# Moving the pool branch of a fused decoder layer from the per-tile front to the start of the merge stage

### What does this kernel compute?

```
h      = rmsnorm(x, g_mix)
proj   = h @ w_in      # columns: q latents 256 | kv latents 128 | rope key 32 | pool channels 512 | gates 2 x 1024
y_attn = mla_branch(q_lat, kv_lat, k_rope_in, ...) @ w_attn_out
y_pool = pool_branch(pool_in, w_pool, pool_scale) @ w_pool_out
x      = x + (sigmoid(g_a) * y_attn + sigmoid(g_p) * y_pool) @ w_o
x      = x + moe(rmsnorm(x), ...)        # top 4 of 32 experts
x      = x + sigmoid(rmsnorm(x) @ w_ple_gate) * (p @ w_ple)

def pool_branch(u, w_pool, pool_scale):  # u: S x 512, four groups of 128 channels
    # group g: mean over the trailing 2, 4, 8 or 16 tokens (fewer at the start), less u itself,
    # then a 128 x 128 product of its own, then a scale for each channel
    pooled = stack(means) - u
    return einsum('bsgc,gcd->bsgd', pooled, w_pool).reshape(B, S, 512) * pool_scale
```

### What does the change do?

The front makes no pool channels any more; PE, ACT and DVE lose `pool_channels`, `mix`, `keep_u`, `keep_mix` and `windows` there, and their orders are rearranged (a tile's transposes now stand ahead of the heads of two tiles before). Each tile's rope key has a place of its own, so the latents no longer wait for the rotation. The four weight blocks of the pool channels are loaded in the front behind the token tiles into a place that lasts until the merge. When the merge begins, GpSimd makes four sums of these weights, PE makes the channels of all tokens as seven block products of eight 512-column matmuls each, ACT and DVE combine them, and DVE makes the window sums over all 1024 tokens, group by group. The gate products of the second column block go ahead of the mixing product and of the first column's branch outputs; the loop is turned round accordingly. The core of the diff:

```diff
--- before.py
+++ after.py
@@ -169,6 +169,15 @@
+        PAD = POOL_WINDOWS[-1]
+        w_u = view(arena_a, KA * S, G, D)
...
+        HG = G // 2
+        u_quarters = [w_u[:, g:g + HG, k:k + D // 2] for g in (0, HG) for k in (0, D // 2)]
+        ut1, ut2, ut4 = (view(arena_w, 6144 + 1024 * j, HG, D // 2) for j in range(3))
+        w_u_here, mix_here, pool_w_sums = (top.enter_context(nc.semaphore(n)) for n in ("w_u_here", "mix_here", "pool_w_sums"))
...
@@ -518,66 +509,21 @@
...
-                        for n in range(T - 1):
-                            if n != 1:
-                                turn(n)
-                            if n:
-                                pool_channels(n - 1, (0, 1))
+                        turn(0)
+                        latents(0)
+                        for n in range(1, T - 1):
                             latents(n)
-                            if n:
-                                turn_latents(n - 1)
-                                pool_channels(n - 1, (2, 3))
-                                if n >= 2:
-                                    mix(n - 2)
-                                heads(n - 1)
-                        turn(T - 1)
-                        pool_channels(T - 2, (0,))
+                            turn_latents(n - 1)
+                            turn(n + 1)
+                            heads(n - 1)
                         latents(T - 1)
                         turn_latents(T - 2)
-                        pool_channels(T - 2, (1,))
-                        heads(T - 2)
-                        turn_latents(T - 1)
-                        pool_channels(T - 2, (2, 3))
-                        pe.wait_ge(biases_here, 32)
-                        pe.wait_ge(sem("mixed"), T - 3)
-                        for j in range(n_bias):
-                            t = pe.transpose((BL, MIX)[j // 4][:, (j % 4) * P:(j % 4 + 1) * P], b_rows[:, j, :], ident[:, :])
-                        t.then_inc(sem("bias_psum"), 1)
-                        heads(T - 1)
-                        pool_channels(T - 1, (0, 1, 2, 3))
-                        pe.wait_ge(sem("bias_dn"), 1)
-                        mix(T - 3)
 
...
@@ -589,18 +535,25 @@
...
-                        gates(0, 0)
-                        mix(T - 2)
+                        gates(0, 0, range(0, 2))
+                        heads(T - 2)
+                        turn_latents(T - 1)
+                        pe.wait_ge(biases_here, 32)
+                        for j in range(n_bias):
+                            t = pe.transpose((BL, TP1)[j // 4][:, (j % 4) * P:(j % 4 + 1) * P], b_rows[:, j, :], ident[:, :])
+                        t.then_inc(sem("bias_psum"), 1)
+                        heads(T - 1)
+                        gates(0, 0, range(2, K))
                         gates(1, 0)
+                        gates(0, 1, range(0, 2))
                         pe.wait_ge(sem("head_here"), 2)
                         turn_quarter(pe, 0, 0, 0)
                         turn_quarter(pe, 0, 0, 1)
-                        gates(0, 1, range(0, KH))
+                        gates(0, 1, range(2, 5))
                         for j in (2, 3):
                             pe.wait_ge(att("qk_kept"), j - 1)
                             turn_quarter(pe, 0, 0, j)
-                        gates(0, 1, range(KH, K))
...
@@ -817,59 +742,27 @@
...
                         scale(0)
-                        for n in range(T):
-                            if n != 1:
-                                turn(n)
-                            if n == 0:
-                                scale(1)
-                                turn(1)
-                                angles()
+                        turn(0)
+                        scale(1)
+                        turn(1)
+                        angles()
+                        latent(0)
+                        scale(2)
+                        for n in range(1, T):
                             if n >= 2:
                                 heads(n - 2)
-                            if 0 < n < T - 1:
-                                scale(n + 1)
-                            if 2 <= n < T - 1:
-                                windows(n - 2)
-                            if n:
-                                latent_turned(n - 1)
+                            if 2 < n + 2 < T:
+                                scale(n + 2)
+                            latent_turned(n - 1)
+                            if n + 1 < T:
+                                turn(n + 1)
                             latent(n)
+                        heads(T - 2)
                         latent_turned(T - 1)
-                        heads(T - 2)
                         dve.wait_ge(sem("bias_psum"), 1)
-                        dve.tensor_copy(bias_dn[:, :], MIX[:, 0:E * K]).then_inc(sem("bias_dn"), 1)
-                        windows(T - 3)
+                        dve.tensor_copy(bias_dn[:, :], TP1[:, 0:E * K]).then_inc(sem("bias_dn"), 1)
                         heads(T - 1)
-                        windows(T - 2)
-                        windows(T - 1)
                         dve.wait_ge(sem("rotated"), T + 2)
...
@@ -1178,21 +1086,57 @@
...
+                        def channels(j, w, src, start=True, stop=True):
+                            for g in range(HG):
+                                for k in range(KH):
+                                    m = pe.matmul(pairs[j][:, g * BANK:(g + 1) * BANK], w[:, g, k * P:(k + 1) * P], src[:, k, :],
+                                                  start=(start and k == 0), stop=(stop and k == KH - 1), skip_group_check=True)
+                            m.then_inc(sem("u_prod"), 1)
+
+                        def mix():
+                            pe.wait_ge(mix_here, 32)
+                            pe.wait_ge(sem("u_sums"), 5)
+                            for i, (g, n) in enumerate(MIX_ORDER):
+                                if n == 0:
+                                    pe.wait_ge(sem("pooled"), i // 2 + 1)
+                                if i >= 4:
+                                    pe.wait_ge(sem("mixed"), i - 3)
+                                pe.matmul(MIX[i % 4][:, :], w_mix[:, g, :], u_all[:, g, PAD + n * BANK:PAD + (n + 1) * BANK],
+                                          start=True, stop=True).then_inc(sem("mix_psum"), 1)
+
+                        def y_single(w, first=False):
...
+                        channels(0, u11, a11, stop=False)
+                        pe.wait_ge(sem("u_kept"), 1)
+                        channels(0, u21, a12, start=False)
+                        pe.wait_ge(pool_w_sums, 4)
+                        pe.wait_ge(sem("halves"), 3)
+                        channels(3, u12, s3, stop=False)
+                        channels(1, ut1, s1, stop=False)
+                        channels(2, ut2, s2)
+                        pe.wait_ge(sem("halves"), 4)
+                        pe.wait_ge(sem("u_kept"), 3)
+                        channels(1, u22, s4, start=False)
+                        pe.wait_ge(sem("u_sums"), 1)
+                        channels(3, ut4, a22, start=False)
+                        pe.wait_ge(sem("u_sums"), 2)
+                        gates(1, 1)
+                        mix()
                         pe.wait_ge(wy_here, 32)
-                        y_single(wy_first)
+                        y_single(wy_first, first=True)
                         with pe.Fori(0, last_pair) as i:
-                            gates(2 * i + 1, 1)
                             y_pair(i, 0)
                             gates(2 * i + 2, 0)
                             y_pair(i, 1)
-                        gates(K - 1, 1)
+                            gates(2 * i + 3, 1)
...
@@ -1238,12 +1183,23 @@
...
+                        act.wait_ge(sem("u_prod"), 1)
+                        act.activation(u_first, both_banks(0), ACT.Copy).then_inc(sem("u_kept"), 1)
+                        act.wait_ge(sem("u_prod"), 2)
+                        act.activation(u_block(0, 0), both_banks(0), ACT.Copy).then_inc(sem("u_kept"), 1)
+                        act.wait_ge(sem("u_prod"), 4)
+                        act.activation(u_block(1, 1), both_banks(1), ACT.Copy).then_inc(sem("u_kept"), 1)
+                        gates(1, 1, 9, None)
+                        act.wait_ge(mix_here, 32)
+                        for i, (g, n) in enumerate(MIX_ORDER):
+                            act.wait_ge(sem("mix_psum"), i + 1)
+                            act.activation(mixedT[:, g, n * BANK:(n + 1) * BANK], MIX[i % 4][:, :], ACT.Copy, scale=scale_c[:, g:g + 1]
+                                           ).then_inc(sem("mixed"), 1)
                         with act.Fori(0, last_pair) as i:
-                            gates(2 * i + 1, 1, 18 * i + 9, 4 * i + 2)
                             y_first(i, 0)
                             gates(2 * i + 2, 0, 18 * i + 15, 4 * i + 2)
```

(114 more changed lines are left out.)

143 lines of the change are left out of this document (45 added, 98 removed).

### What does the profiler show before the change?

One profiled execution on the slowest core, in us unless ns is written; L12 is line 12 of the kernel. 1 busy time (PEld: TensorE's weight loads), 2 busy tenths in 40 slices (PEclk: granted clock), 3 DMA queues, 4 the chain that ended last, 5 costly groups with the idle time before them and its releaser, 6 DMA issues. The chain is left out here.

```text
span 2394.3 us, 45765 instructions
## 1 busy us (share of the span) xinstructions
PE 2344.3 (98%) x15644; PEld 1601.4 (67%) x15644; DVE 1390.8 (58%) x2549; ACT 473.5 (20%) x1174; POOL 453.3 (19%) x613
## 2 busy tenths in 40 slices
PE   8999999999998999999999999999999999999998
PEld 6775664444444888888888888887656555565544
DVE  4665776322456554455545554555767767676686
ACT  3434552011022100000000000000321212122242
POOL 2451102322434211011111111111010111101150
PEclk9999999999999899999999999999999999999999
DMA  5000002110352898887888888888999999999471
GB/s 152 27 18 10 1 0 66 40 48 26 103 178 88 281 355 311 288 306 278 287 310 298 290 296 321 313 301 302 343 333 348 341 343 348 336 350 331 172 261 74
DMA packets 255930, 531.32 MB, mean 222 GB/s; under 512 B 18869, under 2 KB 68933, under 8 KB 255846
## 3 DMA queue, kind: packets, MB, share of 16 engines
q1 hardware_dynamic: 223198, 472.05, 55.5%
q0 software_dynamic: 17440, 38.97, 5.3%
q10 hardware_dynamic: 15208, 19.14, 2.2%
HBM read 498.24 MB, written 31.87 MB: 221 GB/s over the span
## 5 line engine op out<-in xcount | busy, mean ns | idle before, releaser
L2088 PEld LDWEIGHTS banks<-arena_a,arena_w 128*128 128x128 f32 x4608 | 565.9, 191 | 7.9 <-issue 6.5
L2088 PE MATMUL banks<-arena_a,arena_w 128*128 128x144 f32 (+7 forms) x4608 | 569.8, 287 | 1.0 <-ACT arena_a L2260 1.0
L2141 PE MATMUL banks<-arena_w,arena_a 128*64 128x256 f32 x2688 | 298.6, 380 | 3.0 <-DVE arena_a L2422 1.7
L2141 PEld LDWEIGHTS banks<-arena_w,arena_a 128*64 128x64 f32 x2688 | 193.3, 137 | 107.2 <-issue 14.1
L2522 DVE TENSOR_SCALAR arena_m<-banks,arena_m 128x160 f32<-128x160 f32 x144 | 55.2, 384 | 315.5 <-PE banks L2088 315.0
L1458 POOL DMA_DIRECT2D arena_m<-slot_tokens x32 | 18.8, 586 | 1032.5 <-issue 1032.5
L2315 ACT ACTIVATE arena_m<-arena_m 128x160 f32<-128x160 f32 x144 | 48.5, 337 | 788.7 <-DVE arena_m L2522 477.7
L2096 PE MATMUL banks<-arena_w,arena_a 128*64 128x256 f32 x1728 | 197.5, 381 | 0.0
L2197 PE MATMUL banks<-arena_w,arena_a 128*128 128x512 f32 x448 | 194.6, 592 | 0.0
L2096 PEld LDWEIGHTS banks<-arena_w,arena_a 128*64 128x64 f32 x1728 | 120.9, 137 | 67.6 <-issue 10.4
L2197 PEld LDWEIGHTS banks<-arena_w,arena_a 128*128 128x128 f32 x448 | 84.0, 190 | 100.4 <-issue 100.4
(11 more groups left out here) (459 smaller groups left out, 3592.5 us busy)
## 6 DMA issues: line engine op xcount, KB each, us to landing
arena_w<-in_w_gate_up_dram SPq DMA_DIRECT2D x128, 2048.0 KB, 12.7
arena_w<-in_w_down_dram SPq DMA_DIRECT2D x32, 4096.0 KB, 15.1
expert_rows<-arena_a ACTq DMA_DIRECT2D x104, 128.0 KB, 8.8
arena_a<-in_x_dram SPq DMA_DIRECT2D x16, 512.0 KB, 6.0
arena_w<-in_w_in_dram SPq DMA_DIRECT2D x16, 512.0 KB, 5.4
arena_a<-in_b_down_dram SPq DMA_DIRECT2D x14, 512.0 KB, 15.6
expert_rows<-arena_a ACTq DMA_DIRECT2D x28, 192.0 KB
arena_a<-in_b_down_dram SPq DMA_DIRECT2D x72, 64.0 KB, 13.4
```

The source lines that it names most:

```text
L2088: m = pe.matmul(GU[f % 3][:, to:to + width], w[c][:, k, at:at + P], xT[:, k, 0:width], start=(k == 0), stop=(k == K - 1), skip_group_check ...
L2141: m = pe.matmul(at[h * TH:(h + 1) * TH, :], x[:, k, :], w[:, k, h * QB:(h + 1) * QB], start=(start and k == 0), stop=(stop and k == KH - 1 ...
```

### What were the times without the change?

| what | value |
|---|---|
| time, median of three runs | 2396.76 us |
| the profiled execution | 2395.9 us, span 2394.3 us |
| PE busy | 2344.3 us (98%) |
| DVE, ACT, POOL busy | 1390.8, 473.5, 453.3 us |
| granted TensorE clock, mean | 0.995 |
| first 377 us (front and attention): PE busy | 359.63 us |
| 377 to 646 us (merge): PE busy | 268.42 us |
| 39 to 134 us (front, tiles in full swing): PE, DVE, POOL busy | 94.18, 67.06, 43.59 us |

### What happened to the run time?

Slower: a run takes 0.59% more time than it did.

The kernel with the change took 2412.16 us (median of five runs) against 2395.45 us before in the same series. The ratio is 1.0059, 95% interval 1.0043 to 1.0075: slower by about 14 us. The ratio leaves out one run of 5635.27 us at a mean granted clock of 0.42, which the median of the five counts; the other four lie between 2405.95 and 2412.59 us. The same kernel measured again in a later series took 2402.7 against 2390.26 us, ratio 1.0056 (1.0039 to 1.0074).

A forecast was written before the change was run, and what follows sets the result against it. TensorE was taken to bound both the front's middle and the merge. Its work falls 9 us, new idle time adds 18 us: 9 us slower, 2405 us, range 2395 to 2414 us.

The forecast's parts named there:

- the new idle time: Front and merge: waits opened because the pool channels no longer fill TensorE's time; about 20 us, less 2 us, so 18 us.
- TensorE's work: Front and merge: 57 us of pool channels removed, 48 us of block products added; work falls by 9 us.
- the small mixing products: A wash: eight times about 0.9 us before, eight matmuls of 0.86 us after.
- The front's middle tiles: Five middle tiles: VectorE norms heads and scales next tokens before taking the turned latents; 1.2 us a tile, 6 us.
- The front's start: Second latents wait for the norm of the first, about 3.5 us, plus 1 us before the next transposes.
- 2 us of seams: Seams that close, taken off the roughly 20 us of new idle time; no place given.
- The front's end: Last head chain exposed: two of 10.5 us in succession, only 13.8 us of gate products behind the last heads; 4 us.
- The merge: New waits in the merge: a copy 1.3 us, VectorE's windows 1 us, the first branch pair 3 us.
- the copy between the first products: Merge: a copy between the first two block products costs 1.3 us.
- the windows ahead of the gate sums: Merge: VectorE's windows run into the gate sums, 1 us.
- the first branch pair: Merge: it waits right behind the first column's multiplies of 0.69 us each and GpSimd's sums; 3 us.
- The way to the other side: Front: GpSimd and VectorE keep up, only 8 us idle, about 2395 us; faster by over 0.2% had chance 0.1.

### Why was the prediction right, and what it missed?

The forecast was 9 us slower with a range of 2395 to 2414 us. Measured: 2412.16 us, by the ratio about 14 us slower, inside the range near its upper end. Direction and mechanism held: less work for TensorE, more idle time. Two sizes were off in opposite directions. I put the new idle time at 18 us, and it was 14.3 us in the front and the merge's start; and there was no term for the clock behind the gaps, 6.6 us. That the forecast came within 5 us is in part luck, since the one error hid more than half of the other.

**TensorE's work: right.** I took 57 us of channel matmuls off the front and put 48 us on the merge, with the small mixing products a wash, 9 us less in all. Plain products in the merge took 55.01 us for 64 matmuls, so 56 are 48.1 us; half tiles of the front took 3.57 us from start to start, sixteen of them 57 us.

**The main cause: idle time that the moved matmuls had covered, and half clock behind it.** TensorE was busy in nearly all of both stages before (183.3 of 192.1 us, 86.4 of 86.6 us), so other engines' chains were hidden behind its work. The change took the channel matmuls from where they did this. TensorE's idle time rose by 7.2 us in the front and 7.1 us in the merge's start, 14.3 us against 9 us of work saved, and half clock took 6.6 us in the three stages that had none before. Work saved, idle time and clock give 14.3 + 6.6 - 9 = 12 us of the 13.1 us between the profiles; the rest is 0.7 us less idle time in the attention and about 2 us in seams, such as a longer first matmul behind each gap, which I can't place row by row. The clock's part is shown by a run: throwaway transposes in the gaps of 4.22 and 2.44 us, with the waits for the other engines as long as before, took the kernel from 1.0059 to 1.0035 of the kernel before. In that run's profile the three stages had no half clock at all and were still 6.8 us longer than in the kernel before; that is the part of the idle time less the work saved. The idle time itself is counted in the profiles, and no run took it away: real gate matmuls in the front's gap only moved it (25.06 against 25.20 us from the last turned latents to the first head's turns), and with GpSimd's weight sums taken out of the merge's start the kernel was as slow as it was (1.0069).

**The term that was missing: the half clock.** The sum had no term for what TensorE's clock does behind an idle stretch. The granted clock was 0.57 and 0.58 in the 4 us behind the 4.22 us gap, near its 1.2 GHz level, and the heads took 4.38 us in place of the 2.68 that they took with transposes in the gap. It is 6.6 us in the first profile of the kernel after and 5.1 us in the second; of the former, 1.5 us stood at the second tile, where the second profile had none but 1.7 us at the first. The Trainium skill, "TensorE: Matmul & The Clock Gate", section "Part 1: The HAM clock gate", says that the array's clock stands at half by default and is released by activity, and that the monitor's window runs free, so that the same kernel counts a different number of slow matmuls from run to run. The traces agree: the merge's gap of 2.44 us had half clock behind it in one profile (8.67 us for the product) and none in another of the same kernel (6.97 us, 342.04 to 349.01).

**The front's middle tiles: too high.** I expected 1.2 us of waiting in each of five tiles, 6 us in all, since VectorE norms heads and scales the next tokens before it takes the turned latents. The waits were 0.41, 0.78, 0.37, 0.36 and 0 us, 1.9 us together, and the tiles took 11.1 to 12.1 us. The order of work was read rightly, its length was not: from the end of one tile's heads to the start of the next (36.39 to 43.75 us) the chain over ScalarE and VectorE took 7.4 us, and TensorE had 7.0 us of its own work beside it.

**The front's start.** I expected 4.5 us of new waiting. The second latents waited 2.64 us for the norm of the first, and nothing was waited for ahead of the next transposes: 1.9 us too high. The 2 us of seams that I let close had no rows behind them; two waits of the kernel before in its first tiles, 1.17 and 0.82 us, are indeed gone.

**The front's end: right in size, wrong in place.** I put 4 us behind the last heads, between the gate products and the first head's turns. The wait is 4.22 us and stands ahead of the last heads, since VectorE takes the turned latents only after it has normed the heads before; the gate products behind then fill up to the turns without a gap. Moving gate matmuls ahead showed that both places belong to one chain.

**The merge.** I had 1.3 us for the copy between the first products, 1 us for the windows ahead of the gate sums, 3 us at the first branch pair. Measured: 1.11 us, none, and 1.69 + 1.06 + 0.96 = 3.7 us. Not in my sum: 2.44 us for GpSimd's weight sums. I had not seen that they and VectorE's half sums hold each other up: 4.4 us each for both, against 2.4 to 2.6 and 2.3 us with the weight sums moved into the attention, and their rows end in turn, about 2.2 us apart. The Trainium skill, "GPSIMD Engine Reference", section "8. Key points", says that GpSimd shares its SBUF interfaces with VectorE and contends with VectorE instructions that have two SBUF inputs. Both sums here have two, and the trace agrees. With the weight sums in the attention the merge's start was 4.0 us shorter (2.3 us against a profile without half clock there), but the attention 1.9 us longer, since an instruction of VectorE that TensorE waited for took 2.33 us beside a weight sum in place of 0.49; the total was no faster.

**The way to the other side** (2395 us, if the front ran at TensorE's 11.1 us a tile with 8 us of new idle time) was half real: the tiles came close to it (11.1 to 12.1 us), but the new idle time was 14 us and the clock came on top.

### What carries over to other kernels?

When TensorE is busy all the time, ask of matmuls that are to be moved what they cover where they stand: here 64 us of work left the front and only 52 us of time. A scheme that saves an eighth of the products (6.9 us here) can lose most of it to the copies and sums that feed it, when it stands at a stage's beginning with nothing else to run. Give every new gap of TensorE a second term for the clock behind it: about 1.7 us here, close to the length of some of the gaps; and before filling a gap with real work, check whether the chain behind it, not TensorE, sets the end. Moving another engine's work out of a collision can make a new one where it lands: look at what it will run beside there.

### What did the runs show of the hardware that was not expected?

- Gaps of nearly the same length fare differently. Behind 4.22 us TensorE ran near 0.5 in all four profiles that had it; behind 3.02 us in the one that had it; behind 2.44 us in three of four. In the kernel after itself, the 2.69 us ahead of the second tile's transposes had it behind them (1.97 us for eight records where 1.04 to 1.09 is usual), and 2.64 us a few us later had not (5.83 us for 16 records where 5.75 is usual). At that later place three other profiles (with the weight sums moved into the attention, with transposes in both gaps, and of the kernel after again) had 3.06 us, and none of them had half clock behind it. So the length of the gap alone does not decide.
- Half clock also came without a long gap right ahead of it: at 150 to 152 us in the kernel after the granted clock was 0.50, with waits of 1.03 us and less before it, and only in the kernels that had a wait of 3 to 4.2 us some 30 to 40 us earlier. In the kernel before, the same instructions ran at 1.00. The large transfer beside it (DMA share 0.96) does not explain it: with transposes in the gaps the same transfer ran beside TensorE at full clock. First the kernel after, then, at the same place, the kernel with transposes in both gaps:

```profile
144.00:148.00 4.00, 2.97 (x8) 1.16 (x7) 0.86 (x2) 0.00 (x0) 0.04 (x1) 1.00 0.00 0
148.00:150.00 2.00, 1.49 (x7) 0.72 (x7) 1.91 (x6) 0.36 (x1) 2.00 (x3) 0.95 0.47 142
150.00:152.00 2.00, 2.00 (x5) 0.79 (x4) 0.25 (x1) 0.91 (x3) 0.74 (x2) 0.50 0.96 246
...
146.00:148.00 2.00, 1.95 (x12) 1.38 (x13) 1.01 (x4) 1.23 (x3) 0.74 (x2) 1.00 1.05 307
```

- Throwaway 128x128 transposes that TensorE ran while it waited anyway (3.44 us for 30) did not delay what stood behind them (the heads started 5.37 us behind the turned latents with and without them), and the clock behind them was 1.00 in both profiles that had them.
- GpSimd and VectorE, each with sums of two float32 operands in SBUF, ran in turns: their rows ended about 2.2 us apart, one of the one and one of the other. An instruction of VectorE with one float32 operand (128x512) was held up too: 2.33 us beside a sum of GpSimd, 0.49 us without.
